# A decoder layer on eight cores: the norm vector joined to the first load of x, fewer warming products at the start, and warming products of another form in a norm gap

## The edit

The first eight columns of a new input `x_first` are the norm vector, and behind them lies the front half of the first tile of x; one transfer brings both (2,080 bytes in each partition) in place of two, and who waited for the vector now waits for this transfer. The front half of x lands in a buffer right behind the vector. The number of warming products at the start goes from 26 to 20. In the norm gap the 7 warming products of 128 columns in float32 become 7 pairs in float32r, of 256 and of 128 columns, from a tile of ones of their own, which GpSimd sets at the start.

```diff
     RK_OFF = max(AKT + 4 * KEYS, 2 * ROWB_D)
+    G_FIRST = mem.region(64) + 32
     KV = mem.region(RK_OFF + 2 * SLOT)
+    assert KV == G_FIRST + 4 * KT
+    first = mem.at("first", [128, KT + KT * 128], G_FIRST)
...
     rkT_s = mem.new("rkT_s", [128, NPAIR, DEC_T])
+    ones_r = mem.new("ones_r", [128, 128], F32R)
...
-    mhalf_eps, g_pre_mix = mem.new("mhalf_eps", [128, NH + 1]), mem.new("g_pre_mix_t", [128, KT])
+    mhalf_eps, g_pre_mix = mem.new("mhalf_eps", [128, NH + 1]), first[:, 0:KT]
...
-    x_in = [mem.at(f"x_in{i}", [128, KT, 128], at) for i, at in enumerate((KV, KV + SLOT // 2, V_AT))]
+    x_in = [first[:, KT:].rearrange("p (k n) -> p k n", k=KT)] + [mem.at(f"x_in{i + 1}", [128, KT, 128], at) for i, at in enumerate((KV + SLOT // 2, V_AT))]
...
-    WARM_START, WARM_ROOTS = 26, 7
+    WARM_START, WARM_ROOTS = 20, 7
...
-            sp.dma_start(x_in[0][:, FRONT, :], A["x_win"][0, :, FRONT, :]).then_inc(x_first, 16)
-            sp.dma_start(g_pre_mix[:, :], A["g_pre_mix"]).then_inc(g_landed, 16)
+            sp.dma_start(first[:, 0:KT + KT // 2 * 128], A["x_first"]).then_inc(x_first, 16)
             sp.dma_start(w_raw[0][:, 0, :], A["w_in"][ORDER[0], 0, :, 0, :]).then_inc(w_first, 16)
...
             pool.memset(eps, EPS).then_inc(set_up, 1)
+            pool.memset(ones_r[:, :].bitcast(F32), 1.0).then_inc(set_up, 1)
...
                 if n == 0:
-                    act.wait_ge(g_landed, 16)
+                    act.wait_ge(x_first, 16)
...
                 if n == 0:
-                    dve.wait_ge(g_landed, 16)
+                    dve.wait_ge(x_first, 16)
...
-            keep_warm(WARM_ROOTS)
+            pe.wait_ge(set_up, 5)
+            for _ in range(WARM_ROOTS):
+                for times in (2, 1):
+                    pe.matmul(bank[7][:, 0:128 * times], ones_r[:, :], ones_r[:, :].unsqueeze(1).broadcast_to([128, times, 128]), start=True, stop=True)
...
-    shared["g_pre_mix"] = a["g_pre_mix"][0].reshape(KT, 128).T
...
+            "x_first": np.concatenate([a["g_pre_mix"][0].reshape(KT, 128).T, tokens[padding + window_tiles(c)[0]].reshape(128, KT, 128).transpose(2, 1, 0)[:, 0:KT // 2].reshape(128, -1)], 1),
```

More of the change, by code:

```diff
@@ L355, in hymba_layer @@
     v_ready, S_done, S_ready, gate_ready, zs_grown = map(sem, ("v_ready", "S_done", "S_ready", "gate_ready", "zs_grown"))
-    g_landed = sem("g_landed")
     mine_landed, x_mine_ready, turn_q_ready, own_out, rqT_ready, mix_turned = map(
@@ L757, in _ @@
             pool.wait_ge(mine_landed, 32)
-            pool.wait_ge(g_landed, 16)
+            pool.wait_ge(x_first, 16)
             pool.tensor_tensor(x_mine[:, :, :], x_mine[:, :, :], g_pre_mix[:, :].unsqueeze(2).broadcast_to([128, KT, NT]), ALU.mult).then_inc(x_mine_ready, 1)
```

## What the kernel has to compute

```python
def rmsnorm(x, g):
    y = xf * lax.rsqrt(jnp.mean(xf * xf, axis=-1, keepdims=True) + NORM_EPS) * g
...
    h = rmsnorm(x, g_pre_mix)
    z = h @ w_in                     # 1024 x 3584: retention q, k, v, gate; attention q, k, v
    ...                              # retention heads and dilated window attention
    mix = jnp.concatenate([ro, ao], axis=-1) @ w_out
    x = x + rmsnorm(mix, g_post_mix)
    h = rmsnorm(x, g_pre_ffn)
    gu = h @ w_gu                    # 1024 x 5632
    f = (jax.nn.silu(gate) * up) @ w_down
    x = x + rmsnorm(f, g_post_ffn)
```

## The kernel as it stood

| | |
|---|---|
| three executions | 398.4, 419.94, 421.29 us |
| median | 419.94 us |
| span of the profiled execution, slowest core (7) | 397.2 us |
| spans of the eight cores | 394.1 to 397.2 us |
| TensorE busy, core 7 | 385.1 us (97%) |
| share of TensorE in the chain that ended last | 89% |
| granted TensorE clock, mean, core 7 | 0.993 |
| the same from 13.0 to 16.0 us | 0.50 |
| mean DMA rate over the span | 205 GB/s |

### Profiler output for the unedited kernel

One profiled execution on the slowest core, in us unless ns is written; L12 is line 12 of the kernel. 1 busy time (PEld: TensorE's weight loads), 2 busy tenths in 40 slices (PEclk: granted clock), 3 DMA queues, 4 the chain that ended last, 5 costly groups with the idle time before them and its releaser, 6 DMA issues.

```text
span 397.2 us, 6648 instructions; the slowest of 8 cores (394.1 to 397.2 us)
## 1 busy us (share of the span) xinstructions
PE 385.1 (97%) x2848; PEld 343.0 (86%) x2848; DVE 145.7 (37%) x306; ACT 93.9 (24%) x186; POOL 68.5 (17%) x62
## 2 busy tenths in 40 slices
PE   8899999999999999999999999989999999999992
PEld 8688886777879999989767769989999999999992
DVE  0677898731213571732413221154221221200004
ACT  1757413000000342000444421544000000021110
POOL 1058826420002102037333000000000000000000
PEclk9899999999999999999999999999999999999999
DMA  6858406599519973941995019999999999919992
GB/s 190 278 154 246 135 1 210 125 158 164 147 29 303 307 179 82 213 104 33 236 316 106 10 47 282 314 349 351 330 343 343 340 332 312 348 62 274 175 186 89
DMA packets 21505, 81.47 MB, mean 205 GB/s; under 512 B 4920, under 2 KB 8888, under 8 KB 17046
## 3 DMA queue, kind: packets, MB, share of 16 engines
q1 hardware_dynamic: 21476, 81.05, 71.8%
HBM read 79.29 MB, written 10.09 MB: 225 GB/s over the span
## 4 chain that ended last, share of the span: by engine, by line
PE 89%; DMA 4%; DVE 3%; ACT 2%; issue 0%; SPq 0%; DVEq 0%; ACTq 0%
PE psum L1387 39%; PE psum L1657 19%; PE psum L1669 10%; DMA w_raw<-w_in 4%; PE psum L1599 4%; PE psum L1332 3%; PE psum L1360 2%; PE psum L1525 2%; PE psum L1490 1%; PE psum L1503 1%; PE psum L1456 1%; ACT w_hi L839 1%; PE psum L1405 1%; DVE w_lo L1033 1%; PE psum L1616 1%; PE psum L1433 1%
## 5 line engine op out<-in xcount | busy, mean ns | idle before, releaser
L1657 PE MATMUL psum<-h,gu 128*128 128x136 f32 x704 | 82.2, 279 | 1.1 <-ACT h L964 1.1
L1657 PEld LDWEIGHTS psum<-h,gu 128*128 128x128 f32 x704 | 81.8, 190 | 1.4 <-issue 1.3
L1387 PE MATMUL psum<-w_hi,h_hi 128*128 128x512 f32 x160 | 66.2, 413 | 0.0
L1387 PE MATMUL psum<-w_hi,h_lo 128*128 128x512 f32 x160 | 63.2, 395 | 0.0
L1387 PE MATMUL psum<-w_lo,h_hi 128*128 128x512 f32 x160 | 63.0, 394 | 0.0
L1669 PE MATMUL psum<-f_t,wd 128*128 128x136 f32 x352 | 40.9, 279 | 0.0
L1669 PEld LDWEIGHTS psum<-f_t,wd 128*128 128x128 f32 x352 | 40.8, 190 | 0.0
L1387 PEld LDWEIGHTS psum<-w_hi,h_hi 128*128 128x128 f32 x160 | 30.1, 188 | 7.0 <-issue 0.9
L1387 PEld LDWEIGHTS psum<-w_hi,h_lo 128*128 128x128 f32 x160 | 30.0, 188 | 7.1
L1387 PEld LDWEIGHTS psum<-w_lo,h_hi 128*128 128x128 f32 x160 | 30.2, 189 | 5.6
L839 ACT ACTIVATE w_hi<-w_raw,g_pre_mix_t 128x512 fp32r<-128x512 f32 x32 | 21.3, 717 | 45.0 <-DMA w_raw<-w_in 44.8
(11 more groups left out here) (200 smaller groups left out, 464.2 us busy)
## 6 DMA issues: line engine op xcount, KB each, us to landing
gu<-w_gu SPq DMA_DIRECT2D x22, 1024.0 KB, 18.1
wd<-w_down SPq DMA_DIRECT2D x8, 1408.0 KB, 23.4
w_raw<-w_in SPq DMA_DIRECT2D x15, 512.0 KB, 7.2
w_two<-w_in SPq DMA_DIRECT2D x6, 1024.0 KB, 10.2
wo<-w_out SPq DMA_DIRECT2D x8, 512.0 KB, 9.9
ks_sample<-cache_k SPq DMA_DIRECT2D x8, 510.0 KB, 17.3
vs_sample<-cache_v SPq DMA_DIRECT2D x8, 510.0 KB, 20.3
x_in<-x_win SPq DMA_DIRECT2D x7, 512.0 KB, 7.2
```

Source lines behind the costliest of these rows:

```text
L1387: mm = pe.matmul(out, x, w, start=(k, m) == (0, 0), stop=(k, m) == (KT - 1, len(terms) - 1))
L1657: mm = pe.matmul(gate_up_bank(i, n)[:, 0:NT], gu[n % len(gu)][:, i, k, :], h2[:, k, :], start=(k == 0), stop=(k == KT - 1))
```

## Timing with the edit

Run time went up by 5.5%.

| | before | changed kernel |
|---|---|---|
| six executions on the first chip | 398.4, 419.94, 421.29, 457.58, 420.58, 398.19 us | 420.37, 455.27, 419.94, 419.96, 420.48, 420.07 us |
| median | 420.26 us | 420.22 us |
| ratio that the comparison gives | | 1.0551, 95% interval 1.052 to 1.0582 |
| span of the profiled execution, slowest core | 397.2 us | 418.2 us |
| TensorE busy on that core | 385.1 us | 406.3 us |

The medians are equal, and the ratio says 5.5% slower: it leaves out executions in which one half of the chip (cores 0 to 3 or 4 to 7) ran longer at a lower clock, and of the changed kernel it kept two in which two cores of each half did so at once. The view of the cores shows this for the profiled one.

What follows compares the result with a forecast made beforehand. TensorE was taken to bound the kernel, busy for 385.1 of 397.2 us. From 398.4 us, 0.8 gained at the start, 0 in the norm gap and 0.2 lost to the clock gave 397.8 us, range 396 to 421.

Steps and rivals of the forecast that it cites:

- the other two took 5% more, which nothing here touches: Whole execution: two earlier executions were 5% longer, untouched by the change; a median among such ones would be near 419 us.
- in the norm gap worth 0 us: Norm gap: the chain to the next products, released by ScalarE, doesn't contain the warming products; their new form gains 0 us.
- The start: Kernel start: loads 0.46 us earlier and six fewer warming products, freeing 1.9 us, partly lost to later waits; 0.5 to 1 us gained.
- The clock at the start: Before the first product: longer idle time may lengthen or advance the half-clock stretch, costing 0 to 1.6 us, counted as 0.2.
- The strongest way to a slower end: Behind the start and the norm gap: TensorE at half clock some 3.5 us more, 1.7 us each, giving 401.5 us.

## Looking back

### Why the prediction of no change was wrong

The prediction was 397.8 us, 0.8 us gained at the start and nothing in the norm gap, or near 419 us if the median fell among longer executions. The median did fall there, 420.22 us, and so did that of the kernel before, 420.26 us.

**The main cause.** In both executions of the changed kernel that the ratio of 1.055 rests on, cores 0, 1, 6 and 7 ran the feed-forward part at a granted clock of 0.81. In the profiled one of the two that is 146 products in 20 us against 175 at full clock, which adds 1056 x (20/146 - 20/175) = 24 us; its other four cores took 392.8 to 394.3 us, where the kernel before took 394.1 to 397.2 us. Such executions came in all 6 of the changed kernel on the first chip, where 4 of 6 of the kernel before were as long (419.9 us or more), so by that chip alone the odds of the two kernels can't be told apart (a chance of 0.45 for such a split, were they equal): that the ratio set two executions with this level against the two of before without it is in part luck. On a second chip the level came in 10 of 12 executions of the changed kernel and in 16 of 49 of the kernel before. There its two executions with all eight cores at full clock took 397.57 and 397.58 us, and the ratio of such executions was 0.9985 (95% interval 0.9965 to 1.0005).

What raised the odds is the warming products of 256 columns in float32r in the norm gap. With the whole change, with the gap products alone put into the kernel before, and with 256 columns in all 14 of them, 6 of 32 executions on the second chip had all eight cores at full clock; with the float32 products in the gap, in the kernel before and with the start of the change alone, it was 39 of 59 (a chance far below 0.001, were the odds equal). With 14 float32r products of 128 columns, or none, it was 20 of 24. Neighbouring cores (0 and 1, 2 and 3, and so on) fell together each time: 38 of 128 pairs with wide products, 25 of 236 with the float32 ones. On pairs that kept their clock the gap part alone left the span where it was (394.83 us against 394.81).

**The step that failed: "the other two took 5% more, which nothing here touches".** The prediction took the longer executions for a disturbance of the chip with odds of its own. It had a trace at full clock only, so it could not see where the 5% lay. It lies right behind the norm gap, where the change acts, and the odds go with what TensorE does there.

**The step "in the norm gap worth 0 us"** was right as a sum of durations: 1.81 us of products where there had been 1.72, and the same wait of 1.15 us for ScalarE. It was wrong as a statement on the time, since with these products, off the chain as they are, the lower level behind them came more often.

**The start was right in size.** Foreseen were 0.5 to 1 us. With the start of the change alone the mean span of the pairs of cores that kept their clock was 393.97 us against 394.81 us before, 0.84 us less; with the whole change it was 394.07 us, 0.74 us less. (By the slowest core of executions without a lower clock, the start alone had a ratio of 0.9982, 95% interval 0.9953 to 1.0011, which doesn't show the gain by itself.) The way there differed. The prediction counted 0.46 us, the time of one issue, for the joined transfer and 1.9 us for the six warming products fewer, with most of both given back. The weights landed earlier by more than 0.46 us: the split of the first ones started at 5.93 us on core 7 in place of 10.04, at 5.13 in place of 7.66 on core 0. The mean of the first product over the eight cores went from 10.0 to 8.1 us. But much of it was given back as foreseen, by waits for what comes next: core 0 waited 0.49 us for the cast of the second tile of x at 9.78 us. Which of the joined transfer and the six products fewer does more wasn't tried by itself.

**The clock at the start** was counted as 0.2 us against the change. No core of the changed kernel's profile fell to half clock there, where one of eight had done so before for some 3 us behind a wait of 1.1 us, so this term was not there. The longer idle stretch that was feared ahead of the first product didn't come: on core 7 the first weights were split from 5.93 us on, while the warming products were still running, and the first product of the projection started at 7.94 us.

**The strongest way to a slower end** named the clock, but at half for 3.5 us behind the gap, worth 1.7 us. (The two stretches of 1.7 us on top of 397.8 make 401.2 us, not the 401.5 it gave.) Behind the gap that happened only without gap products or with narrow ones of float32r, and those two kernels had spans 0.8 and 0.6 us longer, not 1.7; part of the loss is made good by a wait of TensorE for VectorE of 0.44 us, some 7 us into the feed-forward part, that the cores at full clock have and the cores slowed to half have not; the rest wasn't looked into. The level that did the harm was another, smaller step that lasts to the end of the feed-forward part, 144 us on core 0.

The Trainium skill, TensorE: Matmul & The Clock Gate, Part 1: The HAM clock gate, tells of a peak-current limiter that takes a whole die to 13/16 of the clock within about 5 to 20 us of a third core of that die starting dense products, and holds it while the load lasts. The value agrees (13/16 is 0.8125, the traces show 0.81), and so does the holding (144 us here); the delay was slightly shorter, 4.1 to 4.7 us from a core's own first feed-forward product. The reach doesn't agree: in these runs single pairs of cores fall, and 39 of 59 executions with float32 gap products on the second chip ran all eight cores at full clock through the feed-forward part, so there the measurement decides.

What stays open is why wide float32r products 3 us ahead raise the odds. Their load, the moment at which the cores of a pair enter the next part, or what the products before leave behind would all fit. The traces hold a hint at the second. In the four profiles with wide products in the gap, each core's time from its own start to its first feed-forward product differs by 0.42, 0.45 and 0.57 us between the two cores of the three pairs that fell, and by 0.56 to 1.98 us in the thirteen pairs that didn't. Whether the cores start at the same moment isn't known, and in the two profiles with float32 products pairs 0.09 to 0.21 us apart kept their clock, so nothing is shown by it. Kernels whose profiles show an entry at half clock had 6 of 96 pairs at the lower level, no fewer than the 7 of 88 of the kernel before beside them. Executions of 440 to 458 us, with mean clocks down to 0.81, came with the kernel before on both chips, the changed one on the first, and the start alone, the gap products alone and the products of 256 columns alone on the second; they weren't looked into.

### What to carry to other kernels

Before comparing two kernels on all cores, look at the granted clock and the span of every core in each execution, and count how often each kernel falls to a lower level: this one gains 0.8 us of span on cores that keep their clock and still moved the median of all executions on the second chip from 399 to 420 us. Warming products off the chain were not free of effects here: the clock of the long dense part went with their form, so such a change is tried by itself and many times. At a start that waits for transfers, look at the cores whose data comes early as well: core 0 had its first weights split from 7.66 us on and was still at its warming products at 10 us.

### What the runs showed of the hardware

- By windows of 1 and 2 us, a granted clock of 0.81 began 4.1 to 4.7 us behind a core's first feed-forward product, took neighbouring cores two at a time (0 and 1, or 6 and 7), and held to the end of the part, 144 us on core 0; the same program on the cores beside them stayed at 1.00 and took 24 us less.
- With 2.7 us without products ahead of the feed-forward part the clock went to half for about 3 us on seven of eight cores, and the spans were 0.8 us longer, less than the 24 us of the other level; by median of all executions the kernel without gap products (398.07 us) is ahead of the changed one (420.28 us).
- Fourteen float32r products of 128 columns took 275 ns each (median), as did each of the 14 records that seven float32 products of 128 columns leave; yet behind the former six of eight cores went to half clock in one profile, and behind the latter none of sixteen in two.
- Seven float32r products of 256 columns and seven of 128 took 1.81 us together, those 14 float32 records 1.72 us; a weight load of 190 ns goes with each record in both.
